# Griffin layer's input product: its first four tiles as query tiles over un-normalised sums, corrected after the matmuls

### Which function is being tuned?

```python
def layer_norm(x, g, b):
    xf = x.astype(jnp.float32)
    mu = jnp.mean(xf, -1, keepdims=True)
    var = jnp.mean(jnp.square(xf - mu), -1, keepdims=True)
    return ((xf - mu) * lax.rsqrt(var + LN_EPS)).astype(x.dtype) * g + b
...
def rms_norm(x, w):
    x32 = x.astype(jnp.float32)
    y = x32 * lax.rsqrt(jnp.mean(x32 * x32, axis=-1, keepdims=True) + EPS)
    return (y * w.astype(jnp.float32)).astype(x.dtype)
...
def griffin_swa_mixer(u, w_in, conv_w, conv_b, w_a, b_a, w_x, b_x, lam, sinks, w_out):
    bsz, L, _ = u.shape
    proj = u @ w_in
    gate, xr, q, k, v = jnp.split(
        proj, [D_RNN, 2 * D_RNN, 2 * D_RNN + Q_DIM, 2 * D_RNN + Q_DIM + KV_DIM], axis=-1)
    xr = causal_dwconv(xr, conv_w, conv_b)
    y_a = jax.nn.gelu(gate, approximate=True) * rg_lru(xr, w_a, b_a, w_x, b_x, lam)
    y_b = swa_sink_alibi(q.reshape(bsz, L, N_Q_HEADS, HEAD_DIM),
                         k.reshape(bsz, L, N_KV_HEADS, HEAD_DIM),
                         v.reshape(bsz, L, N_KV_HEADS, HEAD_DIM), sinks).astype(u.dtype)
```

### Which lines change?

Four query tiles take the first places of the product and are multiplied with the un-normalised sums `m`, scaled by the product of the two norms' weights, as soon as the down product's residual is added. Two extra columns carry the scaled weights themselves, so that each result column of them gives what the mean and the bias of the layer norm add to a row. The results are corrected in SBUF on VectorE (`fixed_queries`): mean, deviation, bias and the RMS root. The filler matmuls at this seam go away. The pre-norm sums are taken by TensorE between the raw tiles' k = 5 and k = 6, behind them come two `xr` tiles k by k. GpSimd centres all eight tiles of the layer norm (four before) and makes the low halves of the normalised operand (VectorE before). The order of tiles, splits and convolutions moves accordingly on each engine.

```diff
...
@@ -68,7 +70,7 @@
 HALVED = (7, 8, 9)
-BESIDE = {"in1_0": None, "in1_1": IN1_RAW_BANKS, "in_g": [0, 1, 2, 3, 6, 7] + [0, 1, 2] * 7, "out1_0": OUT1_BANKS, "out1_1": OUT1_BANKS, "up1_0": UP1_BANKS, "up1_1": UP1_BANKS, "up2_0": UP2_BANKS, "in_m": [0, 1, 6, 7] + [2, 0, 1] * 15, "out_m": [0, 5, 2, 3, 0, 1, 2, 3], "up2_1": UP2_BANKS}
+BESIDE = {"in1_0": None, "in1_1": IN1_RAW_BANKS, "in_g": [0, 1, 2, 3, 6, 7, 0, 1, 2, 3, 0, 1] + [2, 0, 1] * 5, "out1_0": OUT1_BANKS, "out1_1": OUT1_BANKS, "up1_0": UP1_BANKS, "up1_1": UP1_BANKS, "up2_0": UP2_BANKS, "in_m": [0, 1, 6, 7] + [2, 0, 1] * 15, "out_m": [0, 5, 2, 3, 0, 1, 2, 3], "up2_1": UP2_BANKS}
@@ -110,7 +112,7 @@
-XR, GK, GV, GQ, GG = [0, 1, 2, 3, 6, 7, 10, 11], 4, 5, [8, 9] + list(range(12, 18)), list(range(18, 26))
+XR, GK, GV, GQ, GG = [4, 5, 6, 7, 10, 11, 12, 13], 8, 9, [0, 1, 2, 3] + list(range(14, 18)), list(range(18, 26))
@@ -186,7 +188,7 @@
         items.append(("product", f"down1_{l}", FT1, [P] * KT))
-    items.append(("product", "in_g", KT, [P] * 26, ((4, "lru_0"), (7, "lru_1"))))
+    items.append(("product", "in_g", KT, [P] * 26, ((6, "lru_0"), (8, "lru_1"))))
     items.append(("product", "out_g", 16, [P] * KT))
...
@@ -493,6 +496,10 @@
         fix_w = shaped(lnv[:, 0:8], 4, 2)
+        rg_hi, rg_lo = halves(arena[:, RAW_G_AT:RAW_G_AT + KT * (T + 2)], KT, T + 2)
+        root_2 = arena[:, ROOT_2_AT:ROOT_2_AT + T]
+        fix_g = shaped(raw_w[:, 16:24], 4, 2)
+        weights_2 = shaped(raw_w[:, 0:16], 2, KT)
         ff1, f_relu = carve([(FT1, S), (4, S)])
@@ -823,7 +830,7 @@
-            def abreast_raw(name, m, sums):
+            def abreast_raw(name, m, sums, raw_at, n, more=None):
@@ -834,11 +841,16 @@
                                 bank_free(prod["first"] + j)
-                            mm = tile(name, step, k, j, lambda k: (rx_hi[:, k, :], rx_lo[:, k, :]), S + 2)
+                            mm = tile(name, step, k, j, raw_at, n)
                             if k == KT - 1:
                                 mm.then_inc(tile_done, 1)
                     if k == SUMS_BEHIND:
                         sums()
+                    if more and k == MORE_BEHIND:
+                        more()
+
+            def raw_at(k):
+                return rx_hi[:, k, :], rx_lo[:, k, :]
...
@@ -1347,18 +1359,15 @@
                 product(f"out1_{l}", lambda k: (g_hi[:, k, :], g_lo[:, k, :]), lambda k: pe.wait_ge(x_ready, 8 * (3 * l + 1) + OUT1_ORDER.index(k) + 1), S, shift, late, OUT1_ORDER, pairs=1)
-                abreast_raw(f"up1_{l}", 2 * l, finish)
+                abreast_raw(f"up1_{l}", 2 * l, finish, raw_at, S + 2)
                 product(f"up1_{l}", x_at, operand_ready(3 * l + 2), S, begun=2, ready_at=4)
                 shift, late, finish = layer_norm(f"down1_{l}", 2 * l + 1)
                 product(f"down1_{l}", lambda k: (f1_hi[:, k, :], f1_lo[:, k, :]), lambda k: pe.wait_ge(f_ready, FT1 * l + k + 1), S, shift, late)
-                if l == DEPTH - 1:
-                    finish()
                 return finish
             def pre_norm():
                 norm = 2 * DEPTH
-                keep_awake(BANK[products["in_g"]["first"]], AWAKE_G)
                 for k in range(KT):
...
@@ -1452,6 +1460,7 @@
                         pe.wait_ge(lru_gated, 8)
+                        pe.wait_ge(fixed, 13)
                     pe.wait_ge(*evac_value(first + (GQ[7] if c == 2 else GQ[j0 + heads - 1])))
@@ -1491,35 +1500,43 @@
-                abreast("in_g", 2, x_at, operand_ready(6), T, range(KT), AWAKE_G, operand_high(6))
+                abreast_raw("in_g", 3, ln_sums, lambda k: (rg_hi[:, k, :], rg_lo[:, k, :]), T + 2, pre_norm)
                 pe.wait_ge(power_ready, 1)
+                step = products["in_g"]["steps"][2]
+                await_slot(step[0])
+                for k in range(KT):
+                    operand_ready(6)(k)
+                    for j in step[1]:
+                        if k == 0:
+                            bank_free(first + j)
+                        mm = tile("in_g", step, k, j, x_at, T)
+                        if k == KT - 1:
+                            mm.then_inc(tile_done, 1)
+                one(XR[2])
+                one(XR[3])
                 one(GK)
                 one(GV)
                 one(XR[4])
+                value_tokens()
                 one(XR[5])
-                value_tokens()
-                one(GQ[0])
                 for n in LRU_ORDER[0:4]:
                     lru_gate(n)
-                one(GQ[1])
+                one(XR[6])
                 for n in LRU_ORDER[4:8]:
                     lru_gate(n)
-                one(XR[6])
                 one(XR[7])
-                one(GQ[2])
-                one(GQ[3])
+                one(GQ[4])
                 scores(0)
-                one(GQ[4])
+                one(GQ[5])
                 for n in LRU_ORDER[8:11]:
                     lru_gate(n)
-                one(GQ[5])
+                one(GQ[6])
                 for n in LRU_ORDER[11:14]:
                     lru_gate(n)
                 scores(1)
-                one(GQ[6])
+                one(GQ[7])
                 for n in LRU_ORDER[14:16]:
                     lru_gate(n)
-                one(GQ[7])
                 turn(0)
...
@@ -1801,6 +1817,12 @@
+                if m == 2 * DEPTH - 1:
+                    if tiles[0] == 0:
+                        tell(act.activation(rg_hi[:, :, T:T + 2], weights_2.rearrange("p c k -> p k c"), ACT.Copy), raw_high)
+                    for k in tiles:
+                        tell(act.activation(rg_hi[:, k, META:T], m_all[:, k, 0:S], ACT.Identity, scale=weights_2[:, 0, k:k + 1]), raw_high)
+                    return
                 if tiles[0] == 0:
@@ -1820,22 +1842,21 @@
                         squares(0, 4)
-                    if t == 4 and m < 2 * DEPTH - 1:
+                    if t == 4:
                         raw_part(m, which, l, range(4))
                     if t == 5:
                         squares(4, 6)
-                    if t == 6 - m % 2 and m < 2 * DEPTH - 1:
+                    if t == 6 - m % 2:
                         raw_part(m, which, l, range(4, 6))
                 held = product(name, behind, hold=True)
                 squares(KT - 2, KT - 1)
                 squares(KT - 1, KT)
-                if m < 2 * DEPTH - 1:
-                    raw_part(m, which, l, range(6, KT))
-                    high_part(held)
+                raw_part(m, which, l, range(6, KT))
+                high_part(held)
                 act.wait_ge(ln_var, m + 1)
                 inverse_root(bank(4, 0, S), rstd[:, 0:S], eps_ln, rstd[:, 0:S])
-                if m < 2 * DEPTH - 1:
+                if m <= 2 * DEPTH - 1:
                     tell(act.activation(rstd[:, 0:S], rstd[:, 0:S], ACT.Exp, scale=-0.5))
@@ -2066,11 +2087,18 @@
                 act.wait_ge(sums_done, 2 * DEPTH + 1)
-                inverse_root(bank(5, 0, T), bank(6, 0, T), eps_rms, root)
+                inverse_root(bank(5, 0, T), bank(6, 0, T), eps_rms, root_2)
+                tell(act.activation(root_2, root_2, ACT.Exp, scale=-0.5))
                 for k in range(KT):
                     act.wait_ge(u_ready, k + 1)
                     tell(act.activation(x_hi[:, k, :], sq_all[:, k, :], ACT.Copy), xh_ready)
-                high_part(held)
+                first = products["in_g"]["first"]
+                for i in range(4):
+                    g = first + GQ[i]
+                    done(g)
+                    act.activation(fix_g[:, i, :], bank(BANK[g], T, T + 2), ACT.Copy, scale=float(HD) ** -0.5 / W_SCALE)
+                    evacuate(qt[:, i, :], g, T, scale=float(HD) ** -0.5)
+                high_part(held + 1)
@@ -2242,66 +2270,63 @@
                 tell(act.activation(lnv[:, 16:24], lnv[:, 16:24], ACT.Ln, bias=1.0), softplus_log)
-                for i in range(4):
-                    conv(i)
-                give(0)
                 give(1)
+                conv(0)
+                conv(1)
+                give(2)
+                conv(2)
+                conv(3)
                 evacuate(kv_t[:, 0, :], first + GK, T)
+                give(3)
                 evacuate(kv_t[:, 1, :], first + GV, T)
                 act.preload_act_table_set("exp_and_others")
-                give(2)
                 conv(4)
-                conv(5)
                 act.wait_ge(v_turned, DEPTH + 1)
                 act.activation(v_swa[:, 0:2, :], shaped(bank(3, 0, 256), 2, P), ACT.Copy)
                 tell(act.activation(v_swa[0:16, 2, :], bank(3, 256, 384, slice(0, 16)), ACT.Copy), v_tok_ready)
-                give(3)
-                query(0)
+                give(4)
+                conv(5)
                 recurrence_gates(0, 4)
-                query(1)
+                give(5)
+                conv(6)
                 recurrence_gates(4, 8)
-                give_lru(0)
-                conv(6)
                 decays(0)
                 conv(7)
```

(127 more changed lines are left out.)

### What does the profiler show before the change?

The page is one execution under the profiler, slowest core; times in us unless marked ns, Lnnn a source line. Parts: engine busy times, 40 slices in busy tenths (PEclk is TensorE's granted clock), DMA queues, the critical chain, the costliest instruction groups (busy, mean ns, idle before and its releaser), DMA issues.

```text
span 1379.8 us, 31437 instructions
## 1 busy us (share of the span) xinstructions
PE 1352.9 (98%) x13296; PEld 1160.5 (84%) x13296; DVE 1037.1 (75%) x1465; ACT 879.2 (64%) x1442; POOL 492.8 (36%) x402
## 2 busy tenths in 40 slices
PE   9999999999999999999999999999999999999997
PEld 7778888887778888888778888889888778988887
DVE  6897975569898854568887988756978866898853
ACT  5686764447665863446895755555787888675652
POOL 0143760124146830225210566503114211366610
PEclk9999999999999999999999999999999999999999
DMA  9543566544443656525336365552643334375551
GB/s 366 186 145 132 179 222 211 192 156 156 141 146 139 234 197 214 188 100 172 123 112 225 141 221 189 169 195 93 222 145 123 108 123 148 129 253 207 198 168 32
DMA packets 37020, 234.64 MB, mean 170 GB/s; under 512 B 4752, under 2 KB 7824, under 8 KB 10384
## 3 DMA queue, kind: packets, MB, share of 16 engines
q1 hardware_dynamic: 36880, 232.63, 49.0%
HBM read 231.57 MB, written 1.05 MB: 169 GB/s over the span
## 4 chain that ended last, share of the span: by engine, by line
PE 78%; DVE 12%; ACT 6%; issue 2%; POOL 1%; DMA 1%; SPq 0%; ACTq 0%; DVEq 0%; POOLq 0%
PE psum L744 22%; PE psum L746 22%; PE psum L745 22%; DVE low L2511 4%; PE psum L848 1%; PE psum L850 1%; PE psum L849 1%; PE psum L969 1%; ACT high L1768 1%; ACT m L2219 1%; PE psum L973 1%; POOL h L3414 1%; POOL m L3412 1%; DMA raw<-stream 1%; DVE arena L2666 1%
## 5 line engine op out<-in xcount | busy, mean ns | idle before, releaser
L2511 DVE SCALAR_TENSOR_TENSOR low<-raw,high 128x2048 f16<-128x2048 f32 (+5 forms) x247 | 518.9, 2107 | 180.2 <-ACT high L1768 179.5
L744 PE MATMUL psum<-u,high 128*128 128x256 f16 (+2 forms) x1924 | 529.8, 275 | 0.6 <-ACT arena L1754 0.4
L746 PE MATMUL psum<-u,low 128*128 128x256 f16 (+2 forms) x1924 | 529.5, 275 | 0.0
L745 PE MATMUL psum<-u,high 128*128 128x256 f16 (+2 forms) x1924 | 529.5, 275 | 0.0
L1768 ACT ACTIVATE high<-raw 128x2048 f16<-128x2048 f32 (+4 forms) x248 | 418.2, 1689 | 119.5 <-PE psum L746 89.8
L744 PE MATMUL psum<-arena,high 128*128 128x256 f16 (+3 forms) x1208 | 331.0, 274 | 1.7 <-DVE arena L3111 1.4
L746 PE MATMUL psum<-arena,low 128*128 128x256 f16 (+3 forms) x1208 | 330.9, 274 | 0.0
L745 PE MATMUL psum<-arena,high 128*128 128x256 f16 (+3 forms) x1208 | 330.9, 274 | 0.0
L744 PEld LDWEIGHTS psum<-u,high 128*128 128x128 f16 x1924 | 188.1, 98 | 32.5 <-issue 3.7
L745 PEld LDWEIGHTS psum<-u,high 128*128 128x128 f16 x1924 | 188.3, 98 | 27.9 <-issue 0.7
L746 PEld LDWEIGHTS psum<-u,low 128*128 128x128 f16 x1924 | 188.2, 98 | 27.3
(11 more groups left out here) (382 smaller groups left out, 1903.0 us busy)
## 6 DMA issues: line engine op xcount, KB each, us to landing
raw<-stream SPq DMA_DIRECT2D x206, 1024.0 KB, 4.8
raw<-stream SPq DMA_DIRECT2D x8, 768.0 KB, 4.3
raw<-stream SPq DMA_DIRECT2D x5, 512.0 KB, 4.4
raw<-stream SPq DMA_DIRECT2D x2, 896.0 KB, 4.5
con<-consts SPq DMA_DIRECT2D x1, 1437.0 KB, 12.3
h<-x_t SPq DMA_DIRECT2D x2, 512.0 KB, 6.0
raw<-stream SPq DMA_DIRECT2D x2, 448.0 KB, 5.5
misc<-small SPq DMA_DIRECT2D x1, 512.0 KB, 13.4
```

The costliest lines, as they stand in the source:

```text
L744: pe.matmul(out, w_hi, x[0], start=start, stop=False)
L745: pe.matmul(out, w_hi, x[1], start=False, stop=False)
L746: return pe.matmul(out, w_lo, x[0], start=False, stop=stop)
L2511: tell(dve.scalar_tensor_tensor(low[:, at:at + w], raw[:, off:off + w], W_SCALE, high[:, at:at + w], ALU.mult, ALU.subtract), split_ready ...
```

### What were the times without the change?

| | |
|---|---|
| time, median of 3 | 1381.71 us (1381.26 to 1381.72) |
| profiled execution, its own time | 1381.62 us |
| its span in the trace | 1379.8 us |
| busy share of the span: TensorE, VectorE, ScalarE, GpSimd | 98%, 75%, 64%, 36% |
| mean granted clock of TensorE, as a share of full speed | 0.999 |
| chain that ended last, by engine | TensorE 78%, VectorE 12%, ScalarE 6%, issue 2%, GpSimd 1%, DMA 1% |
| busy from 596.6 to 608.6 us (the seam) | TensorE 11.19 of 12.00 us, VectorE 8.18, ScalarE 6.57, GpSimd 9.69 |
| busy from 625 to 650 us | TensorE 25.00 of 25.00 us, VectorE 20.58, ScalarE 17.95, GpSimd 13.62 |

### What happened to the run time?

The edit cost 0.84% of the run time.

| | before | after |
|---|---|---|
| time, median | 1381.72 us (1381.26 to 1382.51) | 1393.54 us (1391.95 to 1394.48) |
| profiled execution, its own time / its span | 1381.62 / 1379.8 us | 1391.95 / 1390.2 us |
| TensorE, VectorE, ScalarE, GpSimd busy, share of the span | 98, 75, 64, 36% | 97, 75, 64, 36% |
| mean granted clock | 0.999 | 0.995 |

The ratio is 1.0084 (95% interval 1.0071 to 1.0097): slower by 0.84%, 11.8 us. The profiled execution after is the shortest of its six; between the two traces 10.4 us have to be found.

The account below looks back on a forecast made before the run. TensorE, busy nearly throughout, was taken as the bound; its 5.3 us won at the seam would be given back waiting for VectorE's softmax chain, which ends 2.6 us later. Net +1.5 us gave 1383.2 us, range 1377.5 to 1387.5.

Parts of the forecast that it names:

- the likeliest case: Whole kernel: time within 0.2% of before, chance 0.42; slower by over 0.2% had 0.33, faster by over 0.2% had 0.25.
- The real tiles fill the seam and TensorE has six tiles done 5.3 us earlier: Seam ahead of the input product: tiles replace fillers, six tiles done at 619.5 instead of 624.8, 5.3 us won on TensorE.
- The sum: TensorE's work at the seam from 597.2: 1.3 + 11 + 3.9 + 5.4 = 21.6 us, to 618.8.
- VectorE's corrections delay the first softmax step by 4.9 us: VectorE ahead of softmax: 0.7 later begin + 5.6 corrections + 2.3 weight split - 3.7 idle time = 4.9 us later.
- the idle time that goes: VectorE ahead of the first softmax step: some 3.7 us of its idle time go, subtracted from the delay.
- Behind the first step the chain keeps its length, less one weight split, and ends 2.6 us later: VectorE's softmax chain: starts 4.9 us later, has one split of 2.3 us fewer behind its start, ends 2.6 us later.
- TensorE waits for the chain's end at the output product, less what idle time deeper in the chain absorbs: +1.5 us: Output product: TensorE waits there for what it had won; less idle time absorbed deeper in the chain, +1.5 us.
- The rival: VectorE's idle time takes the corrections, most of the 5.3 us stays: 1377.5 us; faster by over 0.2% had chance 0.25.

### Why was the prediction wrong?

The prediction was 1383.2 us, within 0.2% of before as the likeliest case; measured were 1393.54 us, 0.84% slower, outside its range of 1377.5 to 1387.5 us.

**The main cause** of the loss is the order of ScalarE's program around the first softmax step. The change put the first exponentials ahead of three recurrence gates, the weight split that VectorE wants next behind both, and the split after it behind the last gates. The exponentials need VectorE's softmax maximum, VectorE's next instruction needs the high half of such a split, and both engines run their programs in order. So ScalarE stood 6.6 us for VectorE, and VectorE then 6.6 and 5.0 us for ScalarE. From the first softmax step to the second it took 20.9 us instead of 13.3, and these 7.6 us reached the end undiminished. With ScalarE's order mended, nothing else, the changed kernel took 1385.3 us (ratio to before 1.0024 instead of 1.0084); the old kernel with nothing but such an order took 1394.9 us (1.0092, with a further wait of 3.6 us that the changed kernel has not). "PSUM — Partial Sum Buffer" of the Trainium skill, section "Engine vs sequencer instructions", calls the queues of ScalarE, VectorE and GpSimd strict FIFO; the traces agree: in the 6.6 us that ScalarE stood for the exponentials' operand nothing queued behind them ran.

Step by step:

- *The real tiles fill the seam and TensorE has six tiles done 5.3 us earlier (619.5 us against 624.8).* Right in kind, 4.1 us in size: the sixth tile was done at 621.2 us instead of 625.3. The term missed was GpSimd's. The sum has no wait of TensorE for the low halves of the normalised operand, which GpSimd now makes; it stood 2.2 us for the first. These stand in GpSimd's queue behind the layer norm's bias additions for the eight tiles, which by the old kernel's durations would have been over near 611.8 us (start at 598.9, eight centrings of 0.71 us, additions of 7.2 us together). They ran to 614.5, as GpSimd began 1.2 us later and the additions took 8.9 us. All of this excess is in one of the eight: it took 2.60 us and the others 0.92, and while it ran (from 606.57) VectorE made a weight split (606.11 to 608.39), which it did not make there before. "SBUF — State Buffer" of the Trainium skill, section "Who interferes with whom", says that a VectorE instruction with two SBUF inputs contends with a GpSimd instruction that reads SBUF. The split reads two operands there and the addition one, and the one long addition agrees with it, but no run isolates it.
- *VectorE's corrections delay the first softmax step by 4.9 us.* Right in kind, 2.8 us in size (655.3 against 652.5). The twelve corrections took 5.4 us against 5.6 forecast. The term that was off is the idle time that goes: 3.7 us were put in, and VectorE's waits between 619 us and the first step fell from 5.7 us to none. Leaving the corrections out moved that step by only 1.2 us, in the kernel after as in the one with its order mended, for VectorE then waited 3.7 us for tiles and for high halves. So the load mostly fills time in which VectorE would otherwise wait. With twelve instructions of the same shape added to the old kernel the step came 4.4 us later and the time rose by 0.29%.
- *Behind the first step the chain keeps its length, less one weight split, and ends 2.6 us later.* This is the step that failed. It counted VectorE's work and took for granted that what VectorE waits for is ready. The chain became 7.6 us longer and ended 10.4 us later (the recurrence's scan at 722.2 instead of 711.8). Nor did the split that left the chain save its 2.3 us: it had been between the last softmax step and the scan, and there VectorE waited longer for ScalarE instead (the stretch took 11.86 us before and 11.87 after). The diff showed the move: in ScalarE's list the exponentials stand above the gates and above the split, and in VectorE's list the same split stands between the softmax's maximum and its weights. I had compared the two lists for how many splits lie where, and not for who waits for whom.
- *TensorE waits for the chain's end at the output product, less what idle time deeper in the chain absorbs: +1.5 us.* TensorE had lost its lead before: behind the seam it stood 3.0, 2.7, 2.6, 2.2 and 1.0 us on the way, and 1.4 us at the output product, as before. Nothing was absorbed: the profiled execution is longer by the same 10.4 us.
- *The rival, that idle time absorbs the corrections and 1377.5 us come out.* Not seen. With the order mended and the corrections left out the kernel was level with the old one (1.0007, 0.9992 to 1.0021). So even then the 4.1 us won at the seam did not reach the end.

Of the 0.84%, 0.60 points went with the order; of the 0.24 that stayed, 0.17 went with the corrections, a difference at the edge of the noise. The traces put 1.2 us of it at the first softmax step and 1.4 us at the fifth. There VectorE, with the order mended and the corrections kept, stood 1.44 us for TensorE, whose granted clock was 0.54 from 675 to 680 us and 0.78 from 680 to 685; how much of this wait is the clock stays open. The rest, 0.07, lies within the interval around no difference. The profiled execution of the changed kernel had 10.4 of the median's 11.8 us; the other five had granted clocks of 0.992 or 0.993 against its 0.995, and that the rest is clock is argued, not shown. A lower clock is not the main cause: in that execution it fell to 0.50 to 0.92 from 670 to 690 us, and from the second softmax step to the scan VectorE took 45.96 us, against 45.94 before. With 91 filler matmuls in TensorE's waits the clock stayed at 1.00 until 680 us, and the first step to the second took 20.9 us all the same.

### What carries over to other kernels?

Where engines run hand-ordered programs, count the work and then lay the lists of each pair of engines side by side: if A stands for B with something in its queue that B needs next, both stand, and neither busy shares nor sums of durations show it. Work that waits for nothing, such as splitting the next weights, belongs ahead of the instruction that waits for another engine. The time from one fixed point of the chain to the next (here from softmax step to softmax step: 13.3, 20.9, 12.3 us) told the cause apart better than whole times did, for it moved by no more than 0.01 us with load or fillers.

### What did the runs show of the hardware?

After waits of TensorE the granted clock fell, to 0.50 (1.2 GHz, the lower of its two levels) from 680 to 685 us in the changed kernel, where it was 1.00 from 590 to 760 us before the change. The fall came behind the waits and not with them: from 660 to 670 us TensorE was busy 6.4 of 10 us at a granted clock of 1.00, and the low level showed from 670 on. With 91 filler matmuls in those waits it stayed at 1.00 until 680 us and fell behind the next gap, where TensorE had been busy 2.06 of 5 us; the time did not improve (1394.4 us).
